# S5's sums on GpSimd, and two out products per state group on TensorE in place of four

## The chip, the cores and the metric

The kernel runs on one core of a Trainium2 chip. Its engines are TensorE (PE in the profile; PEld are its weight loads), VectorE (DVE), ScalarE (ACT), GpSimd (POOL) and SyncE (SP, which issues the weight transfers). Each engine takes its own instructions strictly in the order in which the program gives them, and engines wait for each other through semaphores. The metric is the device time of one execution in microseconds (us).

## The reference, cut to what matters

The program is two layers of a first block (attention and state space mixer, MLP) and one layer of a second block. The second block's mixer has three branches: an RWKV scan, MoBA attention and S5. Only S5 is touched. It is a diagonal complex recurrence over 256 steps:

```python
lam_re = mag * jnp.cos(a_im * dt)
lam_im = mag * jnp.sin(a_im * dt)
...
bu_re = jnp.einsum('blgh,gph->blgp', ug, bb_re)
bu_im = jnp.einsum('blgh,gph->blgp', ug, bb_im)
...
_, _, h_re, h_im = lax.associative_scan(_complex_affine_combine, (lr, li, bu_re, bu_im), axis=1)
y = (jnp.einsum('blgp,ghp->blgh', h_re, c_re.astype(f32))
     - jnp.einsum('blgp,ghp->blgh', h_im, c_im.astype(f32)))
```

After the mixer come a layer norm, a router over 32 experts, the experts and a last layer norm.

## The kernel before, in words

The 2048 complex states of S5 (32 groups of 64) are worked off in 8 **parts**. A part is a pair (`j` = 0, 1) of 128 states each, for all 256 steps, so that a tile of a part is 128 partitions by 2 x 256 float32. The recurrence is made real: the inputs are turned by the angle of each step (a product with cos and sin), the two turned components are scanned with the real factor `mag` (`tensor_tensor_scan`), and the results are turned back.

For one part the work goes round the engines like this:

- ScalarE writes the angles (L2887, "s5 cycles"), GpSimd takes whole turns off them by a rounding (L2800) and a subtraction (L2802, "s5 angle"), ScalarE makes sin and cos (L2894 to L2899, "s5 turn").
- PE makes the inputs of the states from `u` (L2822, "s5 in").
- VectorE makes four products of inputs and cos or sin (L3000 to L3004) out of PSUM into `br`, `bi`, `gr`, `gi`, then the two **sums of the turned inputs** (L3006, L3007), then four scans (L3015, into `gr` and `gi`), then four products that turn back (L3019 to L3024, "s5 h"). The sums of these four are not formed: they are left to PE.
- PE makes the **out product** (L2856): for each `j` it adds up four matmuls in PSUM, `cT0` with `br`, `cT1` with `bi`, `cT0` with `gr`, `cT1` with `gi`. Each of these float32 matmuls is two MATMUL records in the trace, so a part has 16.
- VectorE adds the direct term (L2943, called the y product here) one part later.

`s.turned` holds two sets of `br`, `bi`, `gr`, `gi`, used in turn by even and odd parts.

The order of the work is fixed when the program is built. Each engine's program of the second block is woven from generators, one for the RWKV branch, one for the side branches (MoBA, then S5) and on PE and ScalarE one for gates: `weave` takes from each generator what stands up to its next `yield STEP`, in turn. So PE's in and out products of S5 lie between pieces of the RWKV scan (L2386, L2387, L2471, L2357 and so on), and so do VectorE's pieces (L2544, L2555, L2589, L2601 and so on); an engine that waits for S5 holds up the RWKV piece behind it. GpSimd's program is not woven: in this stretch it has S5's angles alone, and after them waits for the end of the branches.

`mark(name)` gives an instruction's completion a name, `wait_ge(name)` waits for it, `wait_own()` waits for all earlier marked work of the same engine.

Of the kernel before, what the change touches and what calls it, by code (L numbers as in the profile page):

```python
# [13 lines left out]
MULT, ADD, SUB, MAX, MIN = ALU.mult, ALU.add, ALU.subtract, ALU.max, ALU.min  # L14

P = 128
SEQ = 256
# [9 lines left out]
ROUND = 1.5 * 2.0 ** 23  # L27
# [252 lines left out]
def as_cols(bank):  # L280
    return bank.rearrange("p (j s) -> p j s", s=SEQ)
# [2509 lines left out]


def s5_angles_gpsimd(c, s):
    pool = c.start.pool
    for part in range(8):
        sin, _ = s.sincos[part % 2]
        yield from pool.wait_ge("s5 cycles", part)
        if part >= 2:
            yield from pool.wait_ge("s5 h", part - 2)
        pool.e.tensor_scalar(sin, s.s5_angle, ROUND, -ROUND, ADD, ADD).then_inc(*pool.mark())  # L2800
        pool.wait_own()
        pool.e.tensor_tensor(s.s5_angle, s.s5_angle, sin, SUB).then_inc(*pool.mark("s5 angle", part))  # L2802


def s5_transposed(s):
    return (s.bb[0], s.bT[0]), (s.bb[1], s.bT[1]), (s.cc[0], s.cT[0]), (s.cc[1], s.cT[1])


def s5_part(part):
    return part // 2, 2 * part, 64 * (part % 2)  # L2810
# [16 lines left out]
def s5_tensor(c, s):  # L2827
    pe, banks = c.side.pe, c.side_banks
    yield STEP
    yield STEP  # L2830
    yield from pe.wait_ge("s5 sides")
    for n, (src, _) in enumerate(s5_transposed(s)):
        flat = src.rearrange("p a b -> p (a b)")
        bank = yield from banks.take(pe, "s5 T", n)
        for k in range(4):
            ins = pe.e.transpose(bank[:, k * P:(k + 1) * P], flat[:, k * P:(k + 1) * P], c.identity)
        ins.then_inc(*pe.mark("s5 T", n))
    yield STEP
    for n in range(4):
        yield from pe.wait_ge("read", "s5 T", n)  # L2840
    yield from pe.wait_ge("read", "s5 u", 1)
    yield STEP
    yield from s5_in_tensor(s, pe, banks, 0)
    for part in range(8):
        yield STEP
        if part + 1 < 8:
            yield from s5_in_tensor(s, pe, banks, part + 1)
        yield STEP
        k, i0, r0 = s5_part(part)
        br, bi, gr, gi = s.turned[part % 2]  # L2850
        yield from pe.wait_ge("s5 h", part)
        bank = yield from banks.take(pe, "s5 out", part)
        for j in range(2):
            ch = slice(r0 + 32 * j, r0 + 32 * j + 32)
            for n, (side, h) in enumerate(((0, br), (1, bi), (0, gr), (1, gi))):
                ins = pe.e.matmul(bank[ch, 0:SEQ], s.cT[side][:, k, ch], h[:, j, :], start=n == 0, stop=n == 3)  # L2856
        ins.then_inc(*pe.mark("s5 out", part))
        yield STEP
    yield from pe.wait_ge("s5 gelu")
    for half in range(2):  # L2860
        name = "s5 glu", half
        c.ring.next(name, s.pieces["glu"][half])
        yield from c.ring.wait_ge(pe, name)
        w = c.ring.view(name)
        for k in (0, 2):
            bank = yield from banks.take(pe, *name, k)
            product_cols(pe, bank, s.s5_yT, w[:, :, k * P:(k + 2) * P], 4).then_inc(*pe.mark(*name, k))
        pe.also("used", *name)
        yield STEP
# [78 lines left out]
def s5_vector(c, s):  # L2948
    dve, banks, u, yT = c.side.dve, c.side_banks, s.u, s.s5_yT
    re, im = s.v["ssm_a_re_2"], s.v["ssm_a_im_2"]  # L2950
    yield from dve.wait_ge("s5 dt")
    dve.e.tensor_tensor(s.mag, re, s.s5_dt, MULT).then_inc(*dve.mark("s5 log mag"))
    dve.e.tensor_tensor(s.th, im, s.s5_dt, MULT).then_inc(*dve.mark())
    yield from sincos_vector(dve, s.cs, s.th, s.s5_turn, "s5")
    yield STEP
    yield from dve.wait_ge("s5 mag")
    yield from dve.wait_ge("s5", "sine")
    yield from dve.wait_ge("landed", "s5")
    for out, x, y, op in ((s.lr, s.mag, s.cs, MULT), (s.li, s.mag, s.sn, MULT), (s.den, re, re, MULT), (s.t1, im, im, MULT)):
        dve.wait_own()  # L2960
        dve.e.tensor_tensor(out, x, y, op).then_inc(*dve.mark())
    dve.wait_own()
    dve.e.tensor_scalar(s.lr, s.lr, -1.0, None, ADD).then_inc(*dve.mark())
    dve.e.tensor_tensor(s.den, s.den, s.t1, ADD).then_inc(*dve.mark())
    dve.wait_own()
    dve.e.reciprocal(s.den, s.den).then_inc(*dve.mark())
    for out, x, y, op in ((s.cr, s.lr, re, MULT), (s.t1, s.li, im, MULT), (s.cr, s.cr, s.t1, ADD), (s.cr, s.cr, s.den, MULT),
                          (s.ci, s.li, re, MULT), (s.t1, s.lr, im, MULT), (s.ci, s.ci, s.t1, SUB), (s.ci, s.ci, s.den, MULT)):
        dve.wait_own()
        dve.e.tensor_tensor(out, x, y, op).then_inc(*dve.mark())  # L2970
    for part in s.bb:
        dve.e.memset(part, 0.0).then_inc(*dve.mark())
    for e in range(2):
        hs, n = slice(64 * e, 64 * e + 64), slice(16 * e, 16 * e + 16)
        crb, cib = (v[hs, :].unsqueeze(2).to_broadcast([64, 16, 16]) for v in (s.cr, s.ci))
        bre, bim, t2 = s.b_re[hs, :, :], s.b_im[hs, :, :], s.t2[hs, :, :]
        for out, x, y, op in ((s.bb[0][hs, :, n], crb, bre, MULT), (t2, cib, bim, MULT),
                              (s.bb[0][hs, :, n], s.bb[0][hs, :, n], t2, SUB), (s.bb[1][hs, :, n], crb, bim, MULT),
                              (t2, cib, bre, MULT), (s.bb[1][hs, :, n], s.bb[1][hs, :, n], t2, ADD)):
            dve.wait_own()  # L2980
            dve.e.tensor_tensor(out, x, y, op).then_inc(*dve.mark())
    yield from group_odd_vector(c, s)
    dve.wait_own()
    for dst, src, sign in ((s.cc[0], s.c_re, 1.0), (s.cc[1], s.c_im, -1.0)):
        for e in range(2):
            ins = dve.e.tensor_scalar(dst[:, :, 64 * e:64 * e + 64], src, s.group_odd[:, e:e + 1], sign, MULT, MULT)
    ins.then_inc(*dve.mark("s5 sides"))
    yield STEP
    dve.e.tensor_scalar(s.th, s.th, 1 / TWO_PI, None, MULT).then_inc(*dve.mark("s5 cycles"))
    yield STEP  # L2990
    for n in range(4):
        yield from dve.wait_ge("read", "s5 T", n)
    for part in range(8):
        k, i0, r0 = s5_part(part)
        br, bi, gr, gi = s.turned[part % 2]
        sin, cos = s.sincos[part % 2]
        yield from dve.wait_ge("s5 turn", part)
        yield from dve.wait_ge("s5 in", part, 1)
        re = as_cols(banks.of("s5 in", part, 0))
        dve.e.tensor_tensor(br, re, cos, MULT)  # L3000
        dve.e.tensor_tensor(gi, re, sin, MULT).then_inc(*dve.mark("read", "s5 in", part, 0))
        im = as_cols(banks.of("s5 in", part, 1))
        dve.e.tensor_tensor(bi, im, cos, MULT)
        dve.e.tensor_tensor(gr, im, sin, MULT).then_inc(*dve.mark("read", "s5 in", part, 1))  # L3004
        dve.wait_own()
        dve.e.tensor_tensor(br, br, gr, ADD)  # L3006
        dve.e.tensor_tensor(bi, bi, gi, SUB).then_inc(*dve.mark())  # L3007
        yield STEP
        if part:
            yield from s5_y_vector(s, dve, banks, part - 1)  # L3010
        dve.wait_own()
        for j in range(2):
            keep = s.mag[:, i0 + j:i0 + j + 1].to_broadcast([P, SEQ])
            for src, dst in ((br, gr), (bi, gi)):
                ins = dve.e.tensor_tensor_scan(dst[:, j, :], keep, src[:, j, :], 0.0, MULT, ADD)  # L3015
        ins.then_inc(*dve.mark())
        yield STEP
        dve.wait_own()
        dve.e.tensor_tensor(br, cos, gr, MULT)  # L3019
        dve.e.tensor_tensor(bi, sin, gr, MULT).then_inc(*dve.mark())  # L3020
        dve.wait_own()
        dve.e.scalar_tensor_tensor(gr, sin, -1.0, gi, MULT, MULT).then_inc(*dve.mark())
        dve.wait_own()
        dve.e.tensor_tensor(gi, cos, gi, MULT).then_inc(*dve.mark("s5 h", part))  # L3024
        yield STEP
    yield from s5_y_vector(s, dve, banks, 7)
    for half in range(2):
        yield STEP
    for half in range(2):
        for k in (0, 2):  # L3030
            yield from dve.wait_ge("read", "s5 glu", half, k)
    dve.e.tensor_tensor(yT, s.glu[0], s.glu[1], MULT).then_inc(*dve.mark("branch", 2))
# [780 lines left out]
```

## Time and profile before

| | us |
|---|---|
| median of 3 runs | 1790.57 (1790.54 to 1796.24) |
| the profiled execution | 1796.08 |
| its span, first to last instruction | 1794.8 |
| PE busy | 1541.8 (86%) |
| PEld busy | 1288.1 (72%) |
| DVE busy | 1007.2 (56%) |
| ACT busy | 779.9 (43%) |
| POOL busy | 226.7 (13%) |

Busy shares are means over the whole program, which has stages with different limits. S5's parts lie between about 1107 and 1235 us of the span, and what a change there is worth is read from that stretch. PEclk is TensorE's granted clock as a share of full speed: 1.0 is 2.4 GHz, 0.5 is 1.2 GHz. A step "x16" in a row means 16 instructions merged.

### The profile page before, as it was taken

To read this page: it belongs to the slowest core of one execution; us is meant where nothing else is said; L and a number is where in the kernel's file an instruction comes from. 1 tells how busy PE (TensorE), PEld (TensorE's weight loads), DVE (VectorE), ACT (ScalarE), POOL (GpSimd) and SP (SyncE) were. 2 spreads that over 40 slices of the span, in tenths; PEclk is the share of its full clock that TensorE was granted. 3 is DMA by queue.
4 is the path that set the end of the run, shared out by engine and by line. 5 is a ranking of instruction groups with operands and counts; after the bars stand their busy time and mean duration, and the time that the engine had idled before them with its cause. 6 is when DMAs were issued, how large, how long until landed. Compare 5 with 4: busy or idle time off the path is not lost. (4 is left out here: it accounts for less than half of the span.)

```text
span 1794.8 us, 21644 instructions
## 1 busy us (share of the span) xinstructions
PE 1541.8 (86%) x8851; PEld 1288.1 (72%) x8851; DVE 1007.2 (56%) x1254; ACT 779.9 (43%) x1137; POOL 226.7 (13%) x337
## 2 busy tenths in 40 slices
PE   2979779997978879998979897788959589999996
PEld 1968669996877769997878786457848466666664
DVE  6557456666564344445473515984153666666665
ACT  3455255445454344444442222323100276666662
POOL 5421100001132000001880001220001000000000
PEclk9897789999887889999999997679969599999998
DMA  9745158776571046554433231001312369999882
GB/s 341 257 180 179 58 187 294 265 256 210 155 263 38 1 165 197 188 189 131 153 110 104 69 106 48 1 0 45 105 41 74 144 234 349 344 339 348 341 313 94
DMA packets 134585, 310.32 MB, mean 173 GB/s; under 512 B 6239, under 2 KB 99766, under 8 KB 114902
## 3 DMA queue, kind: packets, MB, share of 16 engines
q1 hardware_dynamic: 130326, 299.18, 47.1%
q0 software_dynamic: 3584, 8.71, 1.9%
q8 instruction: 70, 1.15, 0.3%
q10 hardware_dynamic: 576, 1.05, 0.2%
q14 instruction: 29, 0.24, 0.0%
HBM read 307.87 MB, written 1.05 MB: 172 GB/s over the span
## 5 line engine op out<-in xcount | busy, mean ns | idle before, releaser
L310 DVE TENSOR_TENSOR mlp_weights_lo<-weights,mlp_weights_hi 128x2048 fp32r<-128x2048 f32 x64 | 146.5, 2291 | 68.4 <-ACT mlp_weights_hi L300 67.5
L251 PE MATMUL bank<-mlp_in_hi,mlp_weights_hi 128*128 128x256 f32 x512 | 147.3, 288 | 10.3 <-DVE mlp_in_lo L694 10.3
L3501 DVE TENSOR_TENSOR expert_pair_lo<-weights,expert_pair_hi 128x2048 fp32r<-128x2048 f32 x53 | 119.9, 2290 | 63.9 <-ACT expert_pair_hi L3492 63.9
L252 PE MATMUL bank<-mlp_in_lo,mlp_weights_hi 128*128 128x256 f32 x512 | 147.0, 287 | 0.0
L253 PE MATMUL bank<-mlp_in_hi,mlp_weights_lo 128*128 128x256 f32 x512 | 147.0, 287 | 0.0
L300 ACT ACTIVATE mlp_weights_hi<-weights 128x2048 fp32r<-128x2048 f32 x64 | 121.9, 1908 | 55.9 <-issue 46.6
L251 PE MATMUL bank<-expert_pair_hi,x_block_hi 128*128 128x512 f32 x280 | 113.9, 407 | 5.2 <-issue 5.2
L253 PE MATMUL bank<-expert_pair_hi,x_block_lo 128*128 128x512 f32 x280 | 110.2, 394 | 0.0
L252 PE MATMUL bank<-expert_pair_lo,x_block_hi 128*128 128x512 f32 x280 | 110.2, 394 | 0.0
L251 PEld LDWEIGHTS bank<-mlp_in_hi,mlp_weights_hi 128*128 128x128 f32 x512 | 100.5, 196 | 12.1 <-issue 11.1
L562 DVE SCALAR_TENSOR_TENSOR ada<-weights,cond,ada 128x2048 f32<-128x2048 f32 x42 | 100.0, 2380 | 2.3 <-DMA weights<-in_w_ada 1.6
L252 PEld LDWEIGHTS bank<-mlp_in_lo,mlp_weights_hi 128*128 128x128 f32 x512 | 100.4, 196 | 1.1
L275 PE MATMUL bank<-hT,weights 128*128 128x256 f32 x448 | 100.0, 381 | 0.7 <-ACT merged L2113 0.6
L253 PEld LDWEIGHTS bank<-mlp_in_hi,mlp_weights_lo 128*128 128x128 f32 x512 | 100.4, 196 | 0.0
L251 PE MATMUL bank<-mlp_weights_hi,hidden_hi 128*128 128x512 f32 x256 | 100.0, 391 | 0.0
L252 PE MATMUL bank<-mlp_weights_lo,hidden_hi 128*128 128x512 f32 x256 | 100.0, 390 | 0.0
L253 PE MATMUL bank<-mlp_weights_hi,hidden_lo 128*128 128x512 f32 x256 | 99.6, 389 | 0.0
L3492 ACT ACTIVATE expert_pair_hi<-weights 128x2048 fp32r<-128x2048 f32 x53 | 99.2, 1907 | 0.0
L275 PEld LDWEIGHTS bank<-hT,weights 128*128 128x128 f32 x448 | 84.0, 190 | 13.4 <-issue 2.2
L1266 DVE TENSOR_TENSOR hidden_lo<-mlp_raw,hidden_hi 128x512 fp32r<-128x512 f32 x32 | 22.1, 692 | 96.8 <-ACT hidden_hi L1245 96.8
L3609 DVE TENSOR_TENSOR y_sorted<-bank,y_sorted 128x512 f32 (+1 forms) x70 | 48.4, 692 | 43.4 <-PE bank L3537 41.5
L1239 ACT ACTIVATE mlp_raw<-bank 128x512 f32<-128x512 f32 x32 | 19.1, 597 | 122.2 <-PE bank L253 122.2
(738 smaller groups left out, 3858.7 us busy)
## 6 DMA issues: line engine op xcount, KB each, us to landing
weights<-in_w_ada SPq DMA_DIRECT2D x48, 1024.0 KB, 5.0
weights<-in_w_in SPq DMA_DIRECT2D x45, 1024.0 KB, 5.1
weights<-in_expert_w_gate SPq DMA_DIRECT2D x35, 1024.0 KB, 4.8
weights<-in_w_up SPq DMA_DIRECT2D x32, 1024.0 KB, 5.5
weights<-in_w_down SPq DMA_DIRECT2D x32, 1024.0 KB, 5.1
weights<-in_expert_w_up SPq DMA_DIRECT2D x18, 1024.0 KB, 6.1
weights<-in_expert_w_down SPq DMA_DIRECT2D x18, 1024.0 KB, 6.7
expert_raw<-in_expert_w_up SPq DMA_DIRECT2D x17, 1024.0 KB, 6.0
```

Of the source, the lines that this page charges most:

```text
L251: pe.e.matmul(out, lhsT[0], rhs[0], start=start, stop=False)
L252: pe.e.matmul(out, lhsT[0], rhs[1], start=False, stop=False)
L253: return pe.e.matmul(out, lhsT[1], rhs[0], start=False, stop=stop)
L275: ins = pe.e.matmul(bank[:, j * SEQ:(j + 1) * SEQ], w[:, k, j * P:(j + 1) * P], xT[:, k, :], start=k == 0, stop=k == tiles - 1)
L300: act.e.activation(self.of(n)[0], ring.view(name), ACT.Copy).then_inc(*act.mark(*self.key, "high", n))
L310: dve.e.tensor_tensor(lo, ring.view(name), hi.bitcast(F32), SUB).then_inc(*dve.mark(*self.key, "low", n))
L562: dve.e.scalar_tensor_tensor(part, ring.view(name), s.cond[:, k:k + 1], part, MULT, ADD).then_inc(*dve.mark(*name))
L1239: act.e.activation(s.raw, as_cols(c.up_banks.of("up", l, n)), ACT.Relu).then_inc(*act.mark("read", "up", l, n))
L1266: dve.e.tensor_tensor(lo, s.raw, hi.bitcast(F32), SUB).then_inc(*dve.mark("hidden low", l, n))
L3492: act.e.activation(pair[0][:, :, i * D_EXPERT:(i + 1) * D_EXPERT], expert_raw(s, kind, n), ACT.Copy).then_inc(*act.mark("expert", "high", ...
L3501: dve.e.tensor_tensor(pair[1][:, :, part], expert_raw(s, kind, n), pair[0][:, :, part].bitcast(F32), SUB).then_inc(*dve.mark("expert", "lo ...
L3609: dve.e.tensor_tensor(part, c.banks[4 + 2 * (n % 2) + half].unsqueeze(1), part, ADD).then_inc(*dve.mark("expert", "added", n, half))
```

## The change

VectorE no longer makes the two sums of the turned inputs, GpSimd does ("s5 inputs"). After the turning back, GpSimd makes two further sums, `br + gr` and `bi + gi` ("s5 states"), so that PE's out product has two matmuls per `j` in place of four. The scans wait for "s5 inputs", the out product waits for "s5 states" in place of "s5 h". GpSimd's program is now one loop in which the angles of the next part stand between the two pairs of sums of a part.

```diff
 def s5_angles_gpsimd(c, s):
     pool = c.start.pool
-    for part in range(8):
-        sin, _ = s.sincos[part % 2]
-        yield from pool.wait_ge("s5 cycles", part)
-        if part >= 2:
-            yield from pool.wait_ge("s5 h", part - 2)
-        pool.e.tensor_scalar(sin, s.s5_angle, ROUND, -ROUND, ADD, ADD).then_inc(*pool.mark())
-        pool.wait_own()
-        pool.e.tensor_tensor(s.s5_angle, s.s5_angle, sin, SUB).then_inc(*pool.mark("s5 angle", part))
+    for part in range(-1, 8):
+        br, bi, gr, gi = s.turned[part % 2]
+        if part >= 0:
+            yield from pool.wait_ge("s5 products", part)
+            pool.wait_own()
+            pool.e.tensor_tensor(br, br, gr, ADD).then_inc(*pool.mark())
+            pool.e.tensor_tensor(bi, bi, gi, SUB).then_inc(*pool.mark("s5 inputs", part))
+        if part + 1 < 8:
+            sin, _ = s.sincos[(part + 1) % 2]
+            yield from pool.wait_ge("s5 cycles", part + 1)
+            if part >= 1:
+                yield from pool.wait_ge("s5 h", part - 1)
+            pool.wait_own()
+            pool.e.tensor_scalar(sin, s.s5_angle, ROUND, -ROUND, ADD, ADD).then_inc(*pool.mark())
+            pool.wait_own()
+            pool.e.tensor_tensor(s.s5_angle, s.s5_angle, sin, SUB).then_inc(*pool.mark("s5 angle", part + 1))
+        if part >= 0:
+            yield from pool.wait_ge("s5 h", part)
+            pool.e.tensor_tensor(br, br, gr, ADD).then_inc(*pool.mark())
+            pool.e.tensor_tensor(bi, bi, gi, ADD).then_inc(*pool.mark("s5 states", part))
...
-        yield from pe.wait_ge("s5 h", part)
+        yield from pe.wait_ge("s5 states", part)
...
-            for n, (side, h) in enumerate(((0, br), (1, bi), (0, gr), (1, gi))):
-                ins = pe.e.matmul(bank[ch, 0:SEQ], s.cT[side][:, k, ch], h[:, j, :], start=n == 0, stop=n == 3)
+            for n, (side, h) in enumerate(((0, br), (1, bi))):
+                ins = pe.e.matmul(bank[ch, 0:SEQ], s.cT[side][:, k, ch], h[:, j, :], start=n == 0, stop=n == 1)
...
-        dve.wait_own()
-        dve.e.tensor_tensor(br, br, gr, ADD)
-        dve.e.tensor_tensor(bi, bi, gi, SUB).then_inc(*dve.mark())
+        dve.also("s5 products", part)
         yield STEP
         if part:
             yield from s5_y_vector(s, dve, banks, part - 1)
-        dve.wait_own()
+        yield from dve.wait_ge("s5 inputs", part)
```

On GpSimd, before, the angles of the parts followed each other with nothing between them (`distance` is the tile of the angles, `chunk_start` and `s5_sin0` take the rounded turns):

```order
L2800 TENSOR_SCALAR s5_sin0_398<-distance_239 128x512
L2802 TENSOR_TENSOR distance_239<-distance_239,s5_sin0_398 128x512
L2800 TENSOR_SCALAR chunk_start_241<-distance_239 128x512
L2802 TENSOR_TENSOR distance_239<-distance_239,chunk_start_241 128x512
L2800 TENSOR_SCALAR s5_sin0_398<-distance_239 128x512
L2802 TENSOR_TENSOR distance_239<-distance_239,s5_sin0_398 128x512
```

On GpSimd now, the same place (L2801 and L2802 are the new sums of the turned inputs, L2809 and L2811 the angles, L2814 and L2815 the new sums of the states):

```order
L2809 TENSOR_SCALAR s5_sin0_398<-distance_239 128x512
L2811 TENSOR_TENSOR distance_239<-distance_239,s5_sin0_398 128x512
L2801 TENSOR_TENSOR s5_br0_390<-s5_br0_390,s5_gr0_392 128x512
L2802 TENSOR_TENSOR s5_bi0_391<-s5_bi0_391,s5_gi0_393 128x512
L2809 TENSOR_SCALAR chunk_start_241<-distance_239 128x512
L2811 TENSOR_TENSOR distance_239<-distance_239,chunk_start_241 128x512
L2814 TENSOR_TENSOR s5_br0_390<-s5_br0_390,s5_gr0_392 128x512
L2815 TENSOR_TENSOR s5_bi0_391<-s5_bi0_391,s5_gi0_393 128x512
L2801 TENSOR_TENSOR s5_br1_394<-s5_br1_394,s5_gr1_396 128x512
```

The angles of part 1 moved behind the input sums of part 0, and the input sums of part 1 stand behind the state sums of part 0.

On PE the out product of part 0 lost the matmuls with `gr` and `gi`; what stands behind it (L2471, a step of the RWKV scan) is the same:

```order
-L2856 MATMUL bank5<-s5_br0_390,s5_cT0_379 32x256
-L2856 MATMUL bank5<-s5_bi0_391,s5_cT1_380 32x256
-L2856 MATMUL bank5<-s5_gr0_392,s5_cT0_379 32x256
-L2856 MATMUL bank5<-s5_gi0_393,s5_cT1_380 32x256
-L2856 MATMUL bank5<-s5_br0_390,s5_cT0_379 32x256
-L2856 MATMUL bank5<-s5_bi0_391,s5_cT1_380 32x256
-L2856 MATMUL bank5<-s5_gr0_392,s5_cT0_379 32x256
-L2856 MATMUL bank5<-s5_gi0_393,s5_cT1_380 32x256
+L2869 MATMUL bank5<-s5_br0_390,s5_cT0_379 32x256
+L2869 MATMUL bank5<-s5_bi0_391,s5_cT1_380 32x256
+L2869 MATMUL bank5<-s5_br0_390,s5_cT0_379 32x256
+L2869 MATMUL bank5<-s5_bi0_391,s5_cT1_380 32x256
```

Four matmuls are left of eight, the first two for `j` = 0 and the last two for `j` = 1; nothing else on PE moved.

## Rows read from the trace of the kernel before

**Rows 1.** Stretches: us, length, busy us (x) of five engines, PEclk, DMA share, GB/s.

```profile
1122.00:1235.00 113.00, 91.51 (x531) 61.60 (x529) 93.88 (x153) 33.35 (x57) 19.65 (x12) 0.75 0.00 1
1128.00:1133.40 5.40, 5.30 (x17) 2.01 (x17) 5.22 (x10) 1.61 (x4) 3.49 (x2) 0.50 0.00 2
1133.40:1137.00 3.60, 3.08 (x21) 2.66 (x20) 2.40 (x6) 1.85 (x4) 0.00 (x0) 0.97 0.00 0
```

**Rows 2.** Line L2856: what PE's idle time before it waited for: us, times.

```profile
  DVE s_gi L3024: 24.9, 9
```

**Rows 3.** Chain of waits in order of time: start, us, what.

```profile
1127.35 0.70 DVE s_gi L3024
1141.50 3.88 PE bank L2856 x16
1200.13 3.58 PE bank L2856 x16
...
1390.75 3.47 PE bank L1061 x16
```

**Rows 4.** Timeline of SP.

```profile
1394.30 0.34 SPq L3472 DMA_DIRECT2D weights<-in_expert_w_gate  x1
```

**Rows 5.** Timeline of GpSimd and, second, ScalarE: start, us, what [idle before <- releaser].

```profile
1110.71 1.26 POOL L2802 TENSOR_TENSOR distance<-distance,s_sin 128x512 f32<-128x512 f32 x1
1112.01 0.63 ACT L2894 ACTIVATE s_sin<-distance 128x512 f32<-128x512 f32 x1 [3.41 <-POOL distance L2802]
1117.73 1.41 POOL L2802 TENSOR_TENSOR distance<-distance,chunk_start 128x512 f32<-128x512 f32 x1
1141.01 1.92 POOL L2800 TENSOR_SCALAR chunk_start<-distance 128x512 f32<-128x512 f32 x1 [9.24 <-DVE s_gi L3024]
1155.93 1.92 POOL L2800 TENSOR_SCALAR s_sin<-distance 128x512 f32<-128x512 f32 x1 [11.64 <-ACT distance L2887]
1157.94 1.34 POOL L2802 TENSOR_TENSOR distance<-distance,s_sin 128x512 f32<-128x512 f32 x1
```

**Rows 6.** Timeline of VectorE in S5's parts.

```profile
1117.93 1.75 DVE L3007 TENSOR_TENSOR s_bi<-s_bi,s_gi 128x512 f32<-128x512 f32 x1
...
1121.28 0.69 DVE L3015 TENSOR_TENSOR_SCAN s_gr<-s_mag,s_br 128x256 f32<-128x256 f32 x1
...
1140.16 0.69 DVE L3024 TENSOR_TENSOR s_gi<-chunk_start,s_gi 128x512 f32<-128x512 f32 x1
...
1157.46 0.69 DVE L3006 TENSOR_TENSOR s_br<-s_br,s_gr 128x512 f32<-128x512 f32 x1
...
1198.20 0.69 DVE L3024 TENSOR_TENSOR s_gi<-chunk_start,s_gi 128x512 f32<-128x512 f32 x1
...
1221.74 0.47 DVE L2943 SCALAR_TENSOR_TENSOR s_yT<-s_u,columns,bank 64x256 f32<-64x256 f32 x1
```

**Rows 7.** Timeline of PE, the out product of part 0 (MATMUL records).

```profile
1128.10 1.06 PE L2856 MATMUL bank<-s_br,s_cT 128*32 128x256 f32 x2 [3.85 <-DVE s_gi L3024]
...
1129.81 0.63 PE L2856 MATMUL bank<-s_gr,s_cT 128*32 128x256 f32 x1
1129.81 0.64 PE L2856 MATMUL bank<-s_br,s_cT 128*32 128x256 f32 x1
```

**Rows 8.** Stretches of the eight out products: busy us of PE, PEld, ACT on them.

```profile
1216.90:1219.80 2.90, 2.81 (x16) 1.33 (x16) 0.00 (x0) 1.00 0.01 3
sum 34.40, PE 33.94 PEld 13.80 ACT 0.00; mean PE 4.24 PEld 1.72 ACT 0.00
```

**Rows 9.** Timeline of PE: the same steps of the RWKV scan at either clock.

```profile
1139.54 1.97 PE L2471 MATMUL bank<-scan_N,scan_N 128*128 128x64 f32 x8
1145.32 1.10 PE L2471 MATMUL bank<-scan_N,scan_Z 128*128 128x64 f32 x8
...
1196.38 3.75 PE L2357 MATMUL bank<-scan_N,scan_PP 128*128 128x128 f32 x16 [6.36 <-DVE scan_N L2559]
...
1203.65 2.05 PE L2357 MATMUL bank<-scan_PP,scan_N 128*128 128x128 f32 x16
```

## The prediction

> **What bounds the kernel now.** I read the stretch of S5 by itself first. Between 1122 and 1235 us PE is busy 91.51 of 113 us and VectorE 93.88, GpSimd 19.65, DMA moves nothing, and PE's granted clock is 0.75 [rows 1]. Two engines that are both busy eight tenths and a mean clock between the two levels are the sign of a relay: each waits for the other in turn. The line of the out product shows the handover: of PE's idle time 24.9 us ended, in 9 waits, with the last product that turns back, L3024 [rows 2]. The chain of waits shows it in order of time: L3024 starts at 1127.35, takes 0.70, and the out product of part 0 starts at 1128.10, 0.05 us later [rows 3, 7]. So the relay runs from VectorE's L3024 over PE's out product into the RWKV piece behind it, and from there back to VectorE. In part 1 PE came 0.65 us later than L3024's end (1140.16 + 0.69 = 1140.85, out product at 1141.50), in part 5 1.24 us (1198.89, 1200.13) [rows 3, 6]; in part 6 the chain goes past the out product, over ScalarE. The other parts start within 0.1 us of L3024's end.
>
> What the stretch loses, the program loses: the experts' first transfer is issued at 1394.30, just as the last products of the mixer's out projection end (1390.75 + 3.47 = 1394.22) [rows 3, 4], so the transfers of the long last stage start later by the same amount.
>
> **The change part by part.** The sum is made against the profiled execution (1796.08, span 1794.8); it lies 5.5 us above the median, and I put the difference on the median.
>
> *State sums, new on the path.* After L3024 GpSimd makes two sums before PE may start. The nearest row is GpSimd's subtraction of the same shape, L2802: 1.26 us undisturbed, 1.41 where VectorE disturbed it [rows 5]. Handovers: VectorE to GpSimd 0.16 (1140.85 to 1141.01), one GpSimd instruction to the next 0.09 (1155.93 + 1.92 = 1157.85 to 1157.94), GpSimd to the next engine 0.04 (1111.97 to 1112.01) [rows 5, 6]. So 0.16 + 1.26 + 0.09 + 1.26 + 0.04 = 2.81, less the 0.05 that PE needed before: 2.76 per part, 3.06 if both are disturbed. Seven parts feel it (part 6 does not); in parts 1 and 5 PE was late anyway, by 1.9 together. 7 x 2.76 - 1.9 = **+17.4**.
>
> *Out product, halved.* Part 0 shows how its 16 records lie: the two of `br` and two of `bi` run alone from 1128.10, one every 0.43 us, and at 1129.81 the first record of `j` = 1 (`br`) starts beside the third matmul of `j` = 0 (`gr`), that is, as soon as `j` = 0 has no more than two matmuls to go [rows 7]. So before, 16 records fill 12 slots, of which 4 stand alone in front. With two matmuls per `j` the condition holds from the start, and 8 records should fill 4 slots: two thirds go. If nothing overlapped there would be 8 slots, and one third would go. The eight stretches hold 33.94 us, 2.81 of it in part 6 [rows 8]. Two thirds of 31.1: **-20.8** (one third: -10.4). I take two thirds, since the rows show the overlap itself.
>
> *Input sums, moved.* VectorE saves two instructions that follow each other at 0.6 us; the scans then wait 2.81 from the last product. Between the first sum and the first scan there were 3.9 us in part 0 (1121.28, and the first sum 0.6 ahead of 1117.93) and in parts 1 to 6 the timeline has such a gap too, filled by RWKV work and the wait for the y product; so the sums fit in. In part 7 only the y product (0.47) stands between [rows 6]: two sums and it are 1.7, so GpSimd's 2.8 cost 1.1. Part 0 gains the 1.06 that L3007 lost there (1.75 against 0.69). Together **0**; bounds -2 and +3.
>
> *Angles, moved.* They now start when the input sums end, which is when the four scans (2.4 us) become free to start. What happens then is in the trace: L3007, with two operands in SBUF, took 1.75 us where it met GpSimd's subtraction (L2802 from 1117.73, itself 1.41), while L3006 took its usual 0.69 at 1157.46 in the middle of GpSimd's rounding (L2800, 1155.93 to 1157.85) [rows 5, 6]. So the rounding (1.92) lets VectorE pass and the subtraction holds it for about 1.06. The subtraction starts 2.0 us after the input sums end, in the last scan or the instruction behind it. Parts 0 to 5 lie on the path: 6 x 1.06 = **+6.3**; nothing, if the scans are past by then.
>
> The Trainium skill's page "SBUF — State Buffer", section "SBUF: two separate sides", has a stricter rule: one pair of ports is shared, and a VectorE instruction with two SBUF inputs and a GpSimd instruction that reads SBUF shut each other out for a whole instruction. For the subtraction the rows agree; for the rounding they do not (0.69). By the rule the sum would be higher by the third rival's price.
>
> *Clock.* PE's clock was 0.50 while out product 0 ran, PE being busy 5.30 of 5.40 us, and 0.97 in the stretch behind it [rows 1]. After the change PE stands 2.8 us longer before each out product and is busy about 1.8 us with it, not 5.3, so I expect some of these rises to come later or not at all. What runs behind costs at 1.2 GHz: L2471 1.97 against 1.10, 16 records of L2357 3.75 against 2.05 [rows 9], 0.9 or 1.7 a time. Six parts have such a piece of the RWKV scan behind them on the path; three of each size make 7.8. I take a little over half, **+4.5**; bounds 0 and 7.8.
>
> Sum: 17.4 - 20.8 + 0 + 6.3 + 4.5 = +7.4. The median would go from 1790.6 to **1798.0** us (+0.4%).
>
> GpSimd itself does not become the bound: its 4 sums and the angles are 4 x 1.35 + 3.3 = 8.7 us in a part, and parts are 113 / 8 = 14 us apart.
>
> **The rivals.**
>
> 1. *VectorE's lead hides the state sums (faster).* VectorE no longer makes 16 sums at 0.6 us, 9.7 together. If the holds stay away as well (6.3), L3024 ends up to 16.0 us earlier over the stretch, and the state sums lie beside PE's other work as in parts 1 and 5: 7.4 - 16.0 = -8.6, 1782.0. It shows as faster from 12.8 of these 16 on. Against it: the scans have to wait for GpSimd's slower sums, so most of the lead is handed back at once. 0.09.
> 2. *No overlap in the short out product.* Then 8 slots are left: 7.4 + 10.4 = +17.8, 1808.4. For it: in rows 7 four records ran alone before `j` = 1 began; against it: the overlap began with two matmuls to go, which is where the new product starts. 0.14.
> 3. *The rounding holds VectorE too.* Then the scans wait 1.92 longer in parts 0 to 5: +11.5 more, 1809.5. One row speaks against it. 0.08.
> 4. *The clock is not touched.* 7.4 - 4.5 = +2.9, 1793.5: no change that can be told. For it: the out product of part 1 was the shorter one, 3.88, and L2471 right behind it still ran at full clock, 1.10 [rows 3, 9]. 0.21.
> 5. *The change does nothing to the end.* The relay has slack elsewhere, in the RWKV branch, that takes up a few us: 1790.6. Against it: rows 2 and 3. 0.06.
>
> My forecast, +5.4 to +13, has 0.42.
>
> **How the numbers follow.** About 0.3%, 5.4 us, is what a measurement of this kernel can tell from no change. Faster: most of rival 1, 0.07. Same: rivals 4 and 5 and the rest of 1, 0.29. Slower: forecast and rivals 2 and 3, 0.64. The range 1791 to 1809 takes in the forecast, rivals 2 and 4 and, at its lower end, part of 5; it leaves out rivals 1 and 3. The likeliest case alone runs from 1796 to 1803.5.
>
> **What the profile after would show.** Each step has its line. PE's idle time before L2869 should end with GpSimd's L2815, about 2.8 us after L3035. The eight out stretches should hold about 11 us at unchanged clock; 23 would be rival 2. L2801 to L2815 should take 1.26 to 1.41 each. Of the 32 scans (L3026) or the instructions behind them about six should take 1.7 us rather than 0.67, each under L2811, none under L2809 (rival 3). The granted clock from 1122 to the end of part 7 should be below 0.75; if it is not, rival 4 holds. If the first scan of a part starts later than 3 us after its last product in more than parts 0 and 7, the input sums were not covered and that term was too low. Wrong altogether would be the prediction if out products start without waiting for GpSimd.

## The result and the profile after

The changed kernel was slower: median 1806.91 us (1801.39 to 1809.66, 7 runs) against 1790.64 (1790.46 to 1796.24, 7 runs), ratio 1.0084 [1.0070, 1.0098], about +15 us. On a second chip (z1 below) the ratio was 1.0051 [1.0032, 1.0069], about +9. The direction was forecast and the time lay in the range; the loss was larger than the +7.4 of the sum, on the first chip about twice that.

The profiled execution of after took 1805.96 us (span 1804.7). The windows show where it went. The first row is the stretch of [rows 1]; the second runs from S5's first product on VectorE to the start of the last out product, called **the stretch** from here on:

```profile
1122.00:1235.00 113.00, 78.86 (x422) 57.31 (x418) 86.99 (x136) 31.71 (x56) 62.98 (x42) 0.63 0.00 1
1114.66:1238.44 123.78, 84.74 (x457) 61.38 (x457) 93.58 (x146) 33.63 (x60) 70.08 (x46) 0.62 0.00 1
```

In the kernel before, the stretch has this row:

```profile
1114.80:1228.57 113.77, 89.83 (x513) 60.72 (x513) 100.41 (x162) 33.40 (x60) 22.98 (x14) 0.74 0.00 1
```

So it grew by 10.0 us, while PE lost 5 us and VectorE 7 us of busy time. From the last out product to the end of the span both kernels need the same (566.2 and 566.3 us). The granted clock went from 0.74 to 0.62.

Most of what was forecast of single instructions came true. The wait behind the turning back (line L2869: what PE's idle time before it waited for, us and times; then the windows of the eight out products, the first of them and the sum):

```profile
  POOL s_bi L2815: 64.4, 16
```

```profile
1131.20:1133.20 2.00, 1.93 (x8) 0.57 (x8) 0.00 (x0) 0.50 0.00 0
...
sum 16.25, PE 14.51 PEld 4.42 ACT 0.00; mean PE 1.81 PEld 0.55 ACT 0.00
```

An out product has 8 records in 4 slots, and the eight hold 14.51 us where they held 33.94 [rows 8]: 19.4 less. GpSimd's timeline in part 1, and VectorE's in part 2:

```profile
1132.41 1.26 POOL L2801 TENSOR_TENSOR s_br<-s_br,s_gr 128x512 f32<-128x512 f32 x1 [1.21 <-DVE s_gr L3017]
1133.64 1.27 POOL L2802 TENSOR_TENSOR s_bi<-s_bi,s_gi 128x512 f32<-128x512 f32 x1
1135.07 1.92 POOL L2809 TENSOR_SCALAR s_sin<-distance 128x512 f32<-128x512 f32 x1 [0.16 <-POOL s_bi L2802]
1137.07 2.27 POOL L2811 TENSOR_TENSOR distance<-distance,s_sin 128x512 f32<-128x512 f32 x1
1142.02 1.27 POOL L2814 TENSOR_TENSOR s_br<-s_br,s_gr 128x512 f32<-128x512 f32 x1 [2.68 <-DVE s_gi L3035]
1143.25 1.26 POOL L2815 TENSOR_TENSOR s_bi<-s_bi,s_gi 128x512 f32<-128x512 f32 x1
```

```profile
1149.41 1.06 DVE L3026 TENSOR_TENSOR_SCAN s_gr<-s_mag,s_br 128x256 f32<-128x256 f32 x1
1150.39 0.66 DVE L3026 TENSOR_TENSOR_SCAN s_gi<-s_mag,s_bi 128x256 f32<-128x256 f32 x1
1150.97 0.66 DVE L3026 TENSOR_TENSOR_SCAN s_gr<-s_mag,s_br 128x256 f32<-128x256 f32 x1
1151.55 1.68 DVE L3026 TENSOR_TENSOR_SCAN s_gi<-s_mag,s_bi 128x256 f32<-128x256 f32 x1
```

The last scan is held by the subtraction (L2811 at 1151.32): 1.68 for 0.66. Six instructions were held like this, by 0.7 to 1.0 us each, as forecast, though in parts 0 to 3, 5 and 6 and not in part 4. Not forecast: the rounding (L2809) held a scan too, by 0.4 us, in parts 0, 2, 3 and 6 (here the first one, 1.06). From the end of L3035 to the out product it was 3.00 us in part 0, whose first state sum took 1.65, and 2.61 to 2.63 in the others (forecast 2.81), part 6 among them, which the sum had left out.

The reader should look at what the short out product buys between out products 0 and 1. After, on PE:

```profile
1131.26 1.07 PE L2869 MATMUL bank<-s_br,s_cT 128*32 128x256 f32 x4 [8.13 <-POOL s_bi L2815]
1132.12 1.07 PE L2869 MATMUL bank<-s_bi,s_cT 128*32 128x256 f32 x4
1133.12 1.97 PE L2471 MATMUL bank<-scan_state,scan_N 128*128 128x64 f32 x8
1135.61 1.97 PE L2471 MATMUL bank<-scan_N,scan_P 128*128 128x64 f32 x8 [0.52 <-DVE scan_N L2601]
1137.51 4.20 PE L2835 MATMUL bank<-s_u,s_bT 32*128 32x256 f32 x8
1141.76 1.97 PE L2471 MATMUL bank<-scan_N,scan_N 128*128 128x64 f32 x8
1144.57 1.08 PE L2869 MATMUL bank<-s_br,s_cT 128*32 128x256 f32 x4 [0.84 <-POOL s_bi L2815]
```

The pieces between, in the kernel before (out product 0 starts at 1128.10, out product 1 at 1141.43; L2822 is the in product):

```profile
1133.36 1.21 PE L2471 MATMUL bank<-scan_state,scan_N 128*128 128x64 f32 x8
1135.09 1.10 PE L2471 MATMUL bank<-scan_N,scan_P 128*128 128x64 f32 x8 [0.52 <-DVE scan_N L2601]
1136.12 3.35 PE L2822 MATMUL bank<-s_u,s_bT 32*128 32x256 f32 x8
```

The product itself takes 1.86 us (1131.26 to 1133.12) in place of 5.26: 3.40 saved. The two L2471 cost 0.76 and 0.87 more, the in product 0.85, all at 1.2 GHz now, and 0.84 goes to the wait for the next state sums: 3.32 given back. Out product 1 comes 13.31 us after out product 0, before 13.33.

### The profile page after: what moved, and what is told of

Its sections match the earlier page's. It is cut to its first block and busy times, and to the rows that moved or that the text cites. A ratio compares the mean times of both kernels' runs of the same rounds, so it can differ in the third digit from the quotient of the medians.

```text
span 1804.7 us, 21550 instructions
## 1 busy us (share of the span) xinstructions
PE 1536.5 (85%) x8787; PEld 1288.9 (71%) x8787; DVE 1000.3 (55%) x1238; ACT 780.3 (43%) x1137; POOL 273.8 (15%) x369
## 5 line engine op out<-in xcount | busy, mean ns | idle before, releaser
L251 PE MATMUL bank<-expert_pair_hi,x_block_hi 128*128 128x512 f32 x280 | 114.0, 407 | 5.2 <-issue 5.2
L251 PEld LDWEIGHTS bank<-mlp_in_hi,mlp_weights_hi 128*128 128x128 f32 x512 | 100.5, 196 | 12.1 <-issue 11.1
```

Of the source, the lines that this page charges most:

```text
L251: pe.e.matmul(out, lhsT[0], rhs[0], start=start, stop=False)
```

## The experiments

The theory was that the clock takes back more than the 4.5 counted; rivals were the holds, the waits themselves and, first named for x3, VectorE as the engine that sets the pace. Each kernel ran beside the kernel before on its chip. Of the stretch, the lengths and clocks in one profile each:

| | kernel | ratio to before | stretch, us | clock |
|---|---|---|---|---|
| | before | | 113.8 | 0.74 |
| | after | 1.0084 [1.0070, 1.0098] | 123.8 | 0.62 |
| z1 | after, second chip | 1.0051 [1.0032, 1.0069] | 123.8 | 0.62 |
| x1 | input sums only | 1.0031 [1.0009, 1.0052] | 118.1 | 0.75 |
| x2 | state sums only | 1.0058 [1.0038, 1.0078] | 122.6 | 0.58 |
| x3 | two matmuls, no state sums | 1.0002 [0.9991, 1.0014] | 113.2 | 0.61 |
| x4 | after, PE filled in the wait | 1.0022 [1.0011, 1.0032] | 120.0 | 0.70 |
| y1 | state sums on VectorE | 1.0040 [1.0023, 1.0057] | 118.7 | 0.62 |
| y2 | y1, filled | 1.0005 [0.9988, 1.0022] | 117.2 | 0.72 |
| y3 | after, angles first | 1.0069 [1.0043, 1.0096] | 126.7 | 0.61 |
| y4 | x3, filled | 0.9981 [0.9964, 0.9998] | 112.6 | 0.68 |
| z2 | before, filled | 0.9953 [0.9936, 0.9970] | 106.9 | 0.84 |
| z3 | x3, filled more | 0.9952 [0.9938, 0.9967] | 108.9 | 0.77 |
| z4 | x3 without input sums | 0.9946 [0.9925, 0.9966] | 102.4 | 0.67 |
| w1 | after, filled | 1.0038 [1.0022, 1.0053] | 123.7 | 0.74 |
| w2 | x2, filled | 1.0022 [1.0007, 1.0036] | 119.9 | 0.74 |
| w3 | x1, filled | 0.9984 [0.9973, 0.9995] | 114.0 | 0.83 |
| w4 | before without input sums | 0.9947 [0.9925, 0.9970] | 108.9 | 0.77 |

0.001 is 1.8 us. S5's first product started between 1107 and 1115 us in these profiles, behind work that no edit touches: the profile of x3 has a span 8.2 us shorter than that of before, and its S5 began 8.0 us earlier. So the stretch says more of an edit than one span does.

**x1, x2, x3: one part alone.** The edits, against after (x1: no state sums, four matmuls; x2: VectorE makes the input sums) and against before (x3):

```diff
 x1
-            pool.e.tensor_tensor(br, br, gr, ADD).then_inc(*pool.mark())
-            pool.e.tensor_tensor(bi, bi, gi, ADD).then_inc(*pool.mark("s5 states", part))
 x2
-            pool.e.tensor_tensor(br, br, gr, ADD).then_inc(*pool.mark())
-            pool.e.tensor_tensor(bi, bi, gi, SUB).then_inc(*pool.mark("s5 inputs", part))
 x3
-            for n, (side, h) in enumerate(((0, br), (1, bi), (0, gr), (1, gi))):
+            for n, (side, h) in enumerate(((0, br), (1, bi))):
...
```

> Only the input sums are on GpSimd, with the angles behind them; the out product has its four matmuls and waits for the turning back. The changed kernel came out 15 us over the kernel before, and the sum said 7.4, so some 8 us are to be found. Clock theory (PE's shorter busy runs lose more clock than the 4.5 counted): the out product is as long as before, so the granted clock between the first and the last out product stays near 0.75 and only the holds are left: +6 us, about 1797. Hold theory (GpSimd's sums and subtraction hold VectorE more than counted): most of the missing 8 us are here, +12 to +15, 1803 or more. If the input sums were dearer than the 0 counted, the first scan starts over 3 us after the last product, in more than parts 0 and 7.

> Only the state sums are on GpSimd and the out product has two matmuls; VectorE makes the input sums, so that the angles lie early, as before. The terms left are 17.4 for the state sums, -20.8 for the out product and the clock. Clock theory: granted clock near 0.63 as in the changed kernel, clock term 10 or more, so +7 to +10, 1797 to 1801. Hold theory: the holds under the subtraction are gone, and with a clock term of 4.5 it comes to +1, about 1792.

> The kernel before with two matmuls in place of four per pair of states and no sums at all: the terms with gr and gi are left out of y, so its output is not S5's. It shows the short out product without a wait for GpSimd. If PE's clock did not mind the shorter product: -20.8, about 1770. Clock theory: the clock falls below 0.75 already by the shorter busy run, and 5 to 10 us of the 20.8 are lost: 1775 to 1780. If the out product's length is hidden by VectorE in several parts, the gain is smaller at an unchanged clock.

x1 lost 4.3 us in the stretch (5.6 by the ratio) at an unchanged clock: near the 6.3 counted, and the hold theory's 12 to 15 are out. x2 lost 8.8 (10), about the clock theory's +7 to +10, at a clock of 0.58; the hold theory's +1 is out, but the wait for the sums, which x3 lacks, is not told from the clock here. x3 is the surprise: two thirds of the out product are gone, nothing is waited for, and the stretch is 0.6 us shorter. Its part 1 shows how. PE, then VectorE:

```profile
1120.03 1.07 PE L2856 MATMUL bank<-s_br,s_cT 128*32 128x256 f32 x4 [3.85 <-DVE s_gi L3024]
...
1121.89 1.97 PE L2471 MATMUL bank<-scan_state,scan_N 128*128 128x64 f32 x8
1125.78 1.97 PE L2471 MATMUL bank<-scan_N,scan_P 128*128 128x64 f32 x8 [1.92 <-DVE scan_N L2601]
1127.68 4.20 PE L2822 MATMUL bank<-s_u,s_bT 32*128 32x256 f32 x8
1131.93 1.97 PE L2471 MATMUL bank<-scan_N,scan_N 128*128 128x64 f32 x8
1133.83 1.08 PE L2856 MATMUL bank<-s_br,s_cT 128*32 128x256 f32 x4
```

```profile
1121.58 0.69 DVE L3000 TENSOR_TENSOR s_br<-bank,chunk_start 128x512 f32<-128x512 f32 x1
...
1124.71 0.68 DVE L3007 TENSOR_TENSOR s_bi<-s_bi,s_gi 128x512 f32<-128x512 f32 x1
1125.31 0.42 DVE L2601 TENSOR_TENSOR scan_N<-bank,scan_G 128x256 f32<-128x256 f32 x1
...
1133.94 0.42 DVE L2601 TENSOR_TENSOR scan_N<-bank,scan_G 128x256 f32<-128x256 f32 x1 [2.40 <-PE bank L2471]
```

PE is through its out product early and is done with L2471 at 1123.86. Then it waits 1.92 us for L2601, which stands behind four products and two sums of part 1 in VectorE's program. The three pieces behind run at 1.2 GHz. Out product 1 comes 13.80 us after out product 0, before 13.33. Against before, the wait for L2601 is 1.40 us longer, which is VectorE's part, and the first two L2471 and the in product take 2.48 us more, which is the clock's: 3.88 together, more than the 3.40 that the out product saved.

**x4: PE busy in the wait.** After the turning back PE makes three products that nothing reads, then waits for the state sums:

```diff
-        yield from pe.wait_ge("s5 states", part)
+        yield from pe.wait_ge("s5 h", part)
         bank = yield from banks.take(pe, "s5 out", part)
+        for n in range(3):
+            pe.e.matmul(bank[r0:r0 + 32, 0:SEQ], s.cT[0][:, k, r0:r0 + 32], s.u[:, k, :], start=True, stop=True)
+        yield from pe.wait_ge("s5 states", part)
```

> The changed kernel, in which PE does not stand idle during the state sums: from the end of the turning back it makes three products that nothing reads (into the bank of the out product, which overwrites them), some 2.6 us at half clock, about as long as the wait. Clock theory: PE's busy runs are again as long as before, the granted clock comes back to about 0.75, and 6 to 10 us of the loss go: 1797 to 1801. Hold theory or the wait itself: no change against the changed kernel, 1805 to 1808.

It came out 3.8 us shorter than after in the stretch and at a ratio of 1.0022 against 1.0051 or 1.0084, so 5 us or more. The added work made the kernel faster, and with it the clock rose from 0.62 to 0.70. But 6.2 us of the 10.0 in the stretch remain.

**y1 to y4.** y1 adds two sums to VectorE behind L3024 and has two matmuls; y3 changes the order on GpSimd; y2 and y4 fill PE's waits by numbers per part, a helper that z2, z3 and w1 to w3 use too:

```diff
 y1
-        dve.e.tensor_tensor(gi, cos, gi, MULT).then_inc(*dve.mark("s5 h", part))
+        dve.e.tensor_tensor(gi, cos, gi, MULT).then_inc(*dve.mark())
+        dve.wait_own()
+        dve.e.tensor_tensor(br, br, gr, ADD)
+        dve.e.tensor_tensor(bi, bi, gi, ADD).then_inc(*dve.mark("s5 h", part))
 y4, and z2 with the same numbers
+        bank = yield from banks.take(pe, "s5 out", part)
+        s5_fill(s, pe, bank, part, (0, 0, 0, 0, 0, 6, 0, 0)[part])
         yield STEP
         br, bi, gr, gi = s.turned[part % 2]
+        s5_fill(s, pe, bank, part, (4, 0, 2, 4, 0, 0, 0, 2)[part])
         yield from pe.wait_ge("s5 h", part)
...
```

> No sums on GpSimd: VectorE makes the input sums as before and the two state sums itself behind the turning back; the out product has two matmuls and waits for VectorE. The two sums add 1.25 us to a part's path, about +8.8 over seven parts, with no handover and no hold. At an unchanged clock: 8.8 - 20.8 = -12, about 1780. Clock theory, by the kernel with the short out product and no sums, in which the whole 20.8 were lost: 8.8 - 20.8 + 20 = +8, about 1800, with the clock near 0.6 between first product and last out product.

> The same (state sums on VectorE, two matmuls), and PE makes products that nothing reads in the waits that the traces show before an out product and before the RWKV piece behind the in product of part 6: 18 + 6 matmuls of 0.43 to 0.86 us. Clock theory: the granted clock comes back to 0.75 or more and the halved product pays: -12 or better against the kernel before, 1778 to 1785. If the clock is not the cause, the added products only take time or nothing: 1800 or more.

> The changed kernel with one thing moved on GpSimd: the angles of the next part stand ahead of the input sums of this part, so that the subtraction meets VectorE's products, which read one operand from PSUM, and not the scans. If the subtraction's hold costs the 6.3 us that were counted, the time falls by 5 to 6 against the changed kernel, which lay 15 above the kernel before: 1799 to 1801. If the holds cost nothing on the path, or the input sums now wait for the angles, it stays at 1805 or rises to 1815.

> The kernel with two matmuls and no sums (gr and gi are left out of y), with 12 + 6 products that nothing reads in PE's waits. Without them it was as slow as the kernel before, with the clock at 0.61. Clock theory: with the clock back at 0.74 or more, the 20.8 us of the halved product appear, or most of them: 1770 to 1778. If the 20.8 were hidden beside VectorE's work all along, the clock rises and the time stays within 0.3% of the kernel before.

y1 came as the clock theory had it (+5 in the stretch, +7 by the ratio); but VectorE was busy 10.4 us longer than in x3 and the stretch 5.6 us longer, so VectorE as the pace fits it as well. y2's clock rose to 0.72, but nothing like -12 appeared. In y3 the holds went: where the four scans of part 1 start, all take 0.67 to 0.69:

```profile
1136.93 0.69 DVE L3026 TENSOR_TENSOR_SCAN s_gr<-s_mag,s_br 128x256 f32<-128x256 f32 x1 [1.38 <-POOL s_bi L2811]
1137.53 0.67 DVE L3026 TENSOR_TENSOR_SCAN s_gi<-s_mag,s_bi 128x256 f32<-128x256 f32 x1
```

But the scans now wait for GpSimd, which has the angles to finish first: 4.4 to 5.0 us from the last product to the first scan in parts 0 to 3, where after has 2.6 to 3.5. So the price of a hold by itself was not isolated, and the kernel stood no lower than after. y4 gained 3 us where most of the 20.8 was expected; its clock came to 0.68, not to 0.74.

**z1 to z4.** z3 is y4 with more products in the same places and 17 more behind the out products of parts 0, 3 and 6. z4 leaves out VectorE's two input sums:

```diff
 z4, and w4 on the kernel before
-        dve.wait_own()
-        dve.e.tensor_tensor(br, br, gr, ADD)
-        dve.e.tensor_tensor(bi, bi, gi, SUB).then_inc(*dve.mark())
```

> The changed kernel once more, beside the kernel before on one chip, with more runs of both. From the first product of S5 to its last out product the one profile of it took 10 us longer than the one of before, while the medians lay 15 apart. If the 15 hold, the ratio is again near 1.008; if 10 is the size of the loss, it is 1.0055 or so, and 5 us lay in which executions were drawn.

> The kernel before, unchanged but for 12 + 6 products that nothing reads in PE's waits. It shows what the clock alone is worth. Clock theory: the granted clock between the first product and the last out product goes from 0.74 to 0.85 or so, and the time falls by 3 to 8 us, to 1786 to 1790. If VectorE is the engine that sets the pace there (busy 100 of 113.8 us), the clock rises and the time stays: 1792 to 1794, or gets longer where an added product is late.

> The kernel with two matmuls and no sums (gr and gi are left out of y), with 15 + 6 products that nothing reads in PE's waits ahead of out products and 17 more behind them, where PE waits for VectorE. With the clock up in all of it, what of the 20.8 us is still missing is VectorE's. Clock theory: granted clock 0.8 or more, 1772 to 1780. VectorE theory: clock 0.8 or more, but not faster than the smaller fill: 1786 to 1789.

> Two matmuls and no sums at all: VectorE's two input sums per part are left out too, beside gr and gi in y; the scans read the products. It takes 11 us from VectorE (16 sums at 0.6, and the holds of L3007 in parts 0 and 2). VectorE theory: the halved product was lost because VectorE sets the pace, so these 11 come off: 1781 to 1784. Clock theory: PE at 1.2 GHz sets the pace, and most of the 11 is lost: 1789 to 1793.

z2 and z3 belong together. Windows of the stretch of z2, then of z3:

```profile
1114.79:1221.60 106.81, 93.94 (x584) 61.52 (x580) 100.10 (x162) 33.46 (x60) 23.14 (x14) 0.84 0.00 1
```

```profile
1106.73:1215.60 108.87, 95.48 (x532) 63.59 (x532) 99.29 (x162) 33.11 (x60) 22.85 (x14) 0.77 0.00 1
```

Added products that nothing reads make the kernel before 0.5% faster, 7 us of it in the stretch; it computes the same and is the fastest kernel here that leaves nothing out. The halved out product in z3 adds nothing to that: same ratio, though with other added products and at a lower clock (0.77). VectorE is busy 99 to 100 us of 107 to 109 in both. In z3 VectorE has no idle row from 1119.27 to the products of part 2; the first of those is

```profile
1131.78 0.68 DVE L3011 TENSOR_TENSOR s_br<-bank,s_cos 128x512 f32<-128x512 f32 x1
```

and out product 1 comes 11.56 us after out product 0, in z2, with four matmuls, 11.80. z4 took 10.8 us off x3, as much as the left-out sums had kept VectorE busy (99.0 to 87.9): VectorE's theory, not the clock's. The stretch of x3, then of z4:

```profile
1106.75:1219.91 113.16, 88.95 (x457) 64.60 (x457) 99.02 (x162) 33.14 (x60) 22.85 (x14) 0.61 0.00 1
```

```profile
1109.97:1212.35 102.38, 83.56 (x493) 60.74 (x489) 87.92 (x146) 33.09 (x60) 22.32 (x14) 0.67 0.00 1
```

**w1 to w4.** The fills are sized by the waits in the traces of after, x2 and x1.

> The changed kernel with 28 + 5 products that nothing reads in PE's waits, ahead of the end of the state sums. If the loss is the clock alone, it comes down to where the filled kernel before stands, 1786 (ratio 0.995). If GpSimd's sums cost their waits at any clock, it stays 8 to 12 us above that: 1794 to 1798 (ratio 1.000 to 1.002).

> State sums alone on GpSimd and two matmuls, with 22 + 4 products that nothing reads in PE's waits. At a raised clock the short out product saves little (it did not beat the filled kernel before) and the wait for the state sums is paid where PE's next work is on the path: 5 to 9 us above the filled kernel before, 1791 to 1795. Clock alone: 1786.

> Input sums alone on GpSimd, four matmuls, with 15 + 7 products that nothing reads in PE's waits. VectorE has 9.7 us less to do, so if VectorE set the pace by its busy time, this beats the filled kernel before: 1778 to 1783. If the scans' wait for GpSimd gives the 9.7 back and the holds cost 6.3, it is 4 to 7 us slower than the filled kernel before: 1790 to 1793.

> The kernel before without VectorE's two input sums per part (gr and gi are left out of the scans' inputs); the out product has its four matmuls. With the short out product this took 10 to 11 us away, as much as VectorE was busy with them. If VectorE sets the pace only when the out product is short, PE's long one is now the bound and little comes off: 1789 to 1793. If VectorE's chain is on the path either way, 9 to 11 come off: 1783 to 1785.

w1 had the clock of the kernel before (0.74) and still needed 123.7 us, 16.9 more than z2; its fill, larger than x4's, did not pay. Its products were not late: from the end of the turning back to the out product it is 2.61 to 2.64 us in six parts and 3.00 in part 0, as in after, and only part 6 is later (3.28). w2, at a clock of 0.74, needed 13.0 us more than z2 and w3, at 0.83, 7.2 more: GpSimd's sums cost their waits at a raised clock too. In w3 PE's clock and VectorE's busy time (94.6) were both better than before, and it beat before by 0.2% but not z2. w4 shortened the stretch by 4.8 us and the kernel by 9.5 (few runs, interval 5 to 13): VectorE's sums lie on the path with the long out product as well, though by the stretch only half.

**Which engine the time hangs on.** PE's busy time in the stretch, less that of the added products, is about PE's own work. In w1 the windows of the stretch, for all and then for the added products, leave 97.20 - 22.14 = 75.1 us:

```profile
1112.36:1236.07 123.71, 97.20 (x522) 65.51 (x522) 93.80 (x146) 33.63 (x60) 69.66 (x46) 0.74 0.00 1
1112.36:1236.07 123.71, 22.14 (x66) 8.42 (x66) 0.74 0.00 1
```

After has 84.7, so the clock gave PE 9.7 us back in w1, and the stretch is 0.1 us shorter. With the long out product and no sums on GpSimd it is otherwise: z2's added products take

```profile
1114.79:1221.64 106.85, 11.28 (x36) 4.17 (x36) 0.84 0.00 1
```

so PE's own work fell by 7.1 us against before, and the stretch by 6.9. With the short one y4 has 8.0 us less than x3 for a stretch 0.6 shorter, z3 16.1 for 4.3. For VectorE it is the reverse: without its input sums 11.1 us less busy time gave 10.8 with the short out product (z4) and 12.6 gave 4.8 with the long one (w4). So in these profiles, one of each kernel, the long out product keeps PE on the path, and the short one leaves the path to VectorE.

## Where the prediction was right and where it failed

**The step that failed is the out product's term**, "Two thirds of 31.1: -20.8". The overlap was read rightly: two thirds of the slots went, and the busy time fell by 19.4. But the term was put on the path whole. Alone (x3) it is worth 0.6 us in the stretch, 0.0% by the ratio [-0.1, +0.1]. Two things stood behind it. VectorE was busy 93.88 of 113 us in [rows 1], so that no cut on PE alone could win more than 19 us there, and with the short out product VectorE sets the pace (z4 against w4, y4 and z3 against z2). And the clock, which the long out products had raised, fell from 0.74 to 0.61. VectorE is the larger part: added products, which bring the clock up, win 0.6 (y4) to 4.3 us (z3) of the 20.

**The state sums, +17.4, were too dear.** Each wait was sized well (2.6 to 3.0 for 2.81), but x2 against x3 is +9.5 us (10.0 by the ratios). The same cause would explain it, PE's waits lying beside VectorE's work in some parts; that is argued, not shown.

**Input sums and angles, 0 and +6.3**, held: 4.3 in the stretch, 5.6 by the ratio for x1. The six holds are there. First scans later than 3 us after the last product stand in parts 1, 4 and 5 (3.52, 6.06, 4.82), not in 0 and 7 (2.98, 2.60). Before, the three gaps were 3.33, 5.72 and 3.59, and part 4's is 6.05 in x2, where VectorE makes these sums; so by the sign that the prediction named only part 5 shows a cost, of 1.2 us.

**The clock, +4.5,** is near what x4 gave back in the stretch, 3.8; by the ratios it is 5 to 11, and w1 gave back nothing at a higher clock still. So no single number is shown for it. What was missed is its share in the out product's term, which was counted at an unchanged clock.

**The rivals.** Rival 2 (no overlap) is out: 4 slots, not 8. Rival 3 is out: the scans under the rounding L2809 take 1.06, 0.66, 0.66, so at most one is held, by 0.4, in four parts, 1.5 us together. The prediction had put this at nothing by one row, in which L3006 met only the last 0.39 us of a rounding. The Trainium skill's page "SBUF — State Buffer", section "SBUF: two separate sides", has the two engines shut each other out for whole instructions; here two scans end and a third begins inside one rounding of 1.92 us (L2809 from 1149.31), so the trace agrees for the subtraction and not for this rounding. Rival 4 (clock untouched) is out by 0.63 against 0.75, rival 5 (nothing to the end) by the time. Rival 1 is out by the time; VectorE does set the pace, as it needs, but VectorE saved no time: its sums' place was taken by the wait for GpSimd's slower ones (x1).

The sum, put right by the stretch: the parts measured alone, which hold the clock's share, make -0.6 + 9.5 + 4.3 = 13.2, and together they were 10.0 in both profiles; the 3.2 between are not accounted for. From the forecast that is 7.4 + 20.2 (out product) - 7.9 (state sums) - 2.0 (holds) - 4.5 (clock, now within the others) - 3.2 = 10.0: errors that mostly cancelled, so the number was closer than its reasons. The 15 of the first comparison hold 5 more, and z1 puts the loss at 9 [6, 12]: before lay at 1790.5 in five of seven runs on the first chip and above 1795 in 15 of 19 on the second. Such steps lie ahead of S5 in the profiles; what makes them stays open.

## What to carry to other kernels

When two engines hand work to each other and both are busy for most of a stretch (here 81% and 83%), taking work from one can win no more than the other's idle time there; take that as the cap before any term is put on the path. Ask of each PE piece whether it also keeps the granted clock up: cutting it may slow the pieces behind by as much as it saved, and a few products that nothing reads, placed in PE's waits, tell in one run what the clock is worth. Read that from the length of the stretch: a mean clock can rise and nothing be won (w1). An engine off the path that needs 1.26 us for a sum that VectorE makes in 0.6 is no relief if VectorE or PE waits for it.

## What the runs showed of the hardware

Work added to PE made kernels faster: z2 against before, 8 us less by the ratio, at a granted clock of 0.84 for 0.74. In the other direction of the holds, a row of VectorE instructions with two SBUF operands (scans, L2555, L2556) kept GpSimd's subtraction waiting, 5.90 us at 1196.48 in after for its usual 1.26:

```profile
1196.48 5.90 POOL L2811 TENSOR_TENSOR distance<-distance,s_sin 128x512 f32<-128x512 f32 x1
```

Beside the same row of instructions in w1 the rounding took 6.52 us for its usual 1.92:

```profile
1191.50 6.52 POOL L2809 TENSOR_SCALAR s_sin<-distance 128x512 f32<-128x512 f32 x1 [0.16 <-POOL s_bi L2802]
```
